# Cached keys in a phase of their own, and masks, results and top-k steps moved around the prompt attention

**Trace summary.** How to read it: one execution, slowest core, us unless ns; L and a number is a source line. 1 busy time by engine, 2 the same in 40 slices (tenths; PEclk the granted TensorE clock), 3 DMA queues, 4 the chain that set the end, 5 groups by cost and what they waited for, 6 DMA issues and landing times.

```text
span 1808.9 us, 28267 instructions
## 1 busy us (share of the span) xinstructions
PE 1648.6 (91%) x11966; PEld 1525.3 (84%) x11966; DVE 545.2 (30%) x1036; ACT 536.8 (30%) x679; POOL 549.2 (30%) x206
## 2 busy tenths in 40 slices
PE   6887898767889999999988988999998999999996
PEld 5846766544889999999988878778898999999996
DVE  5279835321131101011122676223433111001113
ACT  4342234211233332222234423110333333222231
POOL 5312303111243333334335443000333433333330
PEclk8868957588889999999998998675998999999998
DMA  5313100143112222322222210005322222222221
GB/s 153 113 47 116 46 1 1 37 149 122 66 47 94 93 76 77 104 89 65 73 92 70 65 53 25 1 1 166 125 71 70 73 90 70 93 93 93 67 73 49
DMA packets 116835, 135.98 MB, mean 75 GB/s; under 512 B 5848, under 2 KB 111594, under 8 KB 114705
## 3 DMA queue, kind: packets, MB, share of 16 engines
q1 hardware_dynamic: 112949, 113.91, 20.1%
q0 software_dynamic: 3456, 20.97, 3.3%
q10 hardware_dynamic: 356, 0.03, 0.0%
HBM read 127.14 MB, written 7.94 MB: 75 GB/s over the span
## 4 chain that ended last, share of the span: by engine, by line
PE 81%; DVE 8%; issue 4%; ACT 3%; DMA 2%; POOL 1%; SPq 0%; DVEq 0%; ACTq 0%; POOLq 0%
PE PS L1761 61%; PE PS L1991 2%; PE PS L1961 2%; PE PS L2244 2%; PE PS L2281 2%; PE PS L2242 1%; PE PS L1847 1%; DVE SC L1278 1%; DVE M L1272 1%; PE PS L2056 1%; PE PS L2276 1%; PE PS L2096 1%; PE PS L2260 1%; PE PS L2210 1%; PE PS L1789 1%
## 5 line engine op out<-in xcount | busy, mean ns | idle before, releaser
L1761 PE MATMUL PS<-HHI,WHI 128*128 128x280 f32 x2304 | 646.6, 298 | 21.6 <-DVE HLO L1200 10.8
L1761 PE MATMUL PS<-HLO,WHI 128*128 128x280 f32 x2304 | 641.6, 295 | 0.0
L598 POOL TENSOR_TENSOR WLO<-RAW,WHI 128x2048 fp32r<-128x2048 f32 (+2 forms) x89 | 365.4, 4106 | 781.5 <-ACT WHI L797 591.9
L1761 PE MATMUL PS<-HHI,WLO 128*128 128x280 f32 x2304 | 489.7, 295 | 0.0
L1761 PEld LDWEIGHTS PS<-HHI,WHI 128*128 128x128 f32 x2304 | 443.5, 192 | 26.9 <-issue 17.5
L1761 PEld LDWEIGHTS PS<-HLO,WHI 128*128 128x128 f32 x2304 | 443.0, 192 | 0.0
L1761 PEld LDWEIGHTS PS<-HHI,WLO 128*128 128x128 f32 x2304 | 373.4, 192 | 0.0
L797 ACT ACTIVATE WHI<-RAW 128x2048 fp32r<-128x2048 f32 x87 | 166.1, 1910 | 148.5 <-PE PS L1761 145.9
L1761 PE MATMUL PS<-ALO,WHI 128*128 128x280 f32 x704 | 192.8, 291 | 0.0
L1761 PE MATMUL PS<-AHI,WHI 128*128 128x280 f32 x704 | 192.8, 291 | 0.0
L1536 DVE TENSOR_TENSOR AT<-PS,SG 128x560 f32<-128x560 f32 x44 | 32.6, 742 | 472.7 <-PE PS L1761 472.7
(11 more groups left out here) (300 smaller groups left out, 1747.7 us busy)
## 6 DMA issues: line engine op xcount, KB each, us to landing
RAW<-in_ffn_w_gate SPq DMA_DIRECT2D x22, 1024.0 KB, 5.3
RAW<-in_ffn_w_up SPq DMA_DIRECT2D x22, 1024.0 KB, 5.2
RAW<-in_ffn_w_down SPq DMA_DIRECT2D x16, 768.0 KB, 4.4
RAW<-in_w_in_odd SPq DMA_DIRECT2D x12, 1024.0 KB, 5.3
RAW<-in_ffn_w_down SPq DMA_DIRECT2D x16, 640.0 KB, 4.2
RAW<-in_w_in_even SPq DMA_DIRECT2D x7, 1024.0 KB, 5.2
RAW<-in_w_out_even SPq DMA_DIRECT2D x4, 1024.0 KB, 5.4
SIN<-in_state_gla SPq DMA_DIRECT2D x8, 512.0 KB, 4.1
```

Of the source, the lines that this page charges most:

```text
L598: pool.tensor_tensor(WLO[:, par, 0:kc, :], RAW[:, par, 0:kc, :], WHI[:, par, 0:kc, :].bitcast(F32), ALU.subtract).then_inc(lo_done, 1)
L1761: ins = pe.matmul(acc[a][:, half, 0:HALF], w[:, slot, k, c0:c0 + P], x[:, k0 + k, HALF * half:HALF * half + HALF], start=first and n == 0 ...
```

**Timings so far.**

| | us |
|---|---|
| three runs | 1805.01, 1816.82, 1835.91 |
| median | 1816.82 |
| profiled execution | 1810.73 |
| its span in the trace | 1808.9 |
| TensorE busy in it | 1648.6 (91%) |

**Task.**

```python
# indexer: which keys a row may look at
s = einsum('bthd,bsd->bths', qi, kidx)              # 8 indexer heads
score = einsum('bths,bth->bts', relu(s), wi)        # + causal mask
_, idx = top_k(score, topk)
# attention over those keys alone, 8 heads, 2 key/value heads
logits = einsum('btkgd,btjkd->btkgj', q, k_sel) * 64 ** -0.5
o = einsum('btkgj,btjkd->btkgd', softmax(masked logits), v_sel)
```

**Modification.**

- **A key phase.** Between the GEMM and the prompt attention TensorE takes 32 steps, one for each quarter of a sequence's cached keys: four transposes (`k_turn`) and a product of 32 columns by 512 keys (`k_logits`, one sequence at a time). ACT alone copies each turned bank; finished logits of four sequences are copied from PSUM to SBUF (SLM, SLN) at steps 16 and 31. Search rounds 21 to 31 lie in these steps, and the search's mask before the attention.
- **Gathers.** Five slots in place of three (two of them borrowed from NRM and from RAW's second slot). Key gather 0 is issued ahead of the later index gathers; the second slab of `out0` is loaded only after the samples' fourth value product.
- **Slab 5** is rounded inside the relu loop, so its `lo` falls in that stage. Transposes of new keys, values and the pooling prefix go inside the GEMM's tiles. Pooling starts after the key phase, its products one unit later.
- **Prompt attention.** The mask is added by DVE in the operation that also takes the maximum (TENSOR_TENSOR_REDUCE, into PR; the exponential works in place). The mask products, row totals and search steps leave the units. Logits wait for that operation, not for the exponential. The turned result goes to bank 3, which it shares with the pooling product; values no longer wait for the parts of the result before.
- **Sample stage.** What is left: mask products, one TENSOR_TENSOR_REDUCE over 128x2048 for each group, exponential, plain transposes, values, and a result scaled on ACT.

```diff
-POOLED_AT = {2 + 4 * g + 2 * half: (g, half) for g in range(4) for half in range(2)}
+POOLED_AT = {3 + 4 * g + 2 * half: (g, half) for g in range(4) for half in range(2)}
...
+        KV_LOADS = [("k", 0, 3), ("k", 1, 4), ("k", 2, 0), ("k", 3, 1), ("k", 4, 2), ("k", 5, 3), ("k", 6, 4), ("k", 7, 0),
+                    ("v", 0, 1), ("v", 1, 2), ("v", 2, 4), ("v", 3, 0), ("v", 4, 3), ("v", 5, 1), ("v", 6, 2), ("v", 7, 0)]
...
-            load_pair(gemms["out0"], 0)
+            load(gemms["out0"].slab0, t["w_out_even"][0].rearrange("(k p) n -> p k n", p=P)[:, :, 0:256], KC, 256)
...
+            sp.wait_ge(spv, 4)
+            load(gemms["out0"].slab0 + 1, t["w_out_even"][0].rearrange("(k p) n -> p k n", p=P)[:, :, 256:512], KC, 256)
             load_pair(gemms["out0"], 1)
...
+            def cached(kind, b):
+
+                at = [x[2] for x in KV_LOADS if x[:2] == (kind, b)][0]
+                if (kind, b) == ("k", 0):
+                    pool.wait_ge(sc_done, 4 * IH)
+                elif (kind, b) == ("k", 1):
+                    pool.wait_ge(lo_done, 8)
+                elif (kind, b) == ("k", 2):
                     pool.wait_ge(kit_tr, 16)
                     pool.wait_ge(ss_done, 8)
+                elif kind == "k" and b >= 5:
+                    pool.wait_ge(turn_tr, 4 * (b - 5) + 4)
+                elif kind == "v" and b < 4:
+                    pool.wait_ge(turn_tr, 4 * (3, 4, 6, 7)[b] + 4)
+                elif (kind, b) == ("v", 4):
+                    pool.wait_ge(pv_done, len(UNITS))
+                elif kind == "v":
+                    pool.wait_ge(spv, (1, 2, 4)[b - 5])
+                src = t["cache_k" if kind == "k" else "cache_v"][0].rearrange("a (s p) h d -> (a s) (p h d)", s=SUB)
+                pool.indirect_dma_start(KV_SLOTS[at], None, src, bass.IndirectOffsetOnAxis(ap=PIX[:, b:b + 1], axis=0)).then_inc(kv_in[at], 16)
...
+            cached("k", 0)
             for n in range(4, 8):
                 kidx(n)
-            for q in range(3):
-                cached(q)
+            for b in range(2, 5):
+                cached("k", b)
 
             pool.wait_ge(ss_done, 8)
...
+            lo(6)
+            lo(7)
+            cached("k", 1)
+            for b in range(5, 8):
+                cached("k", b)
+            for i in range(1, NRB):
+                m, nk = blk(i)
+                pool.wait_ge(nm_ready, i)
+                v = NM[0:m, i, RB * i:RB * i + m]
+                pool.affine_select(out=v, in_=v, pattern=[[-1, m]], compare_op=ALU.is_ge, fill=NEG, base=0, channel_multiplier=1).then_inc(nm_final, 1)
+            for b in range(4):
+                cached("v", b)
             pool.wait_ge(acc_free[0], 8)
...
             pool.wait_ge(sp_ready, 1)
-            pool.wait_ge(comb_done, 10)
+            pool.wait_ge(klog, 32)
...
+            for b in range(4, 8):
+                cached("v", b)
+            pool.wait_ge(sexp, 2)
...
+                    if n == 4:
+                        hi(5)
...
+            for x in range(32):
+                act.wait_ge(turn_tr, x + 1)
+                if x >= 4:
+                    act.wait_ge(klog, x - 3)
+                act.activation(KTC[:, x % 4, :], PS[:, 5 + x % 2, :], ACT.Copy).then_inc(turn_ev, 1)
+                if x in (16, 31):
+                    g = x // 31
+                    for c in range(5):
+                        act.wait_ge(klog, min(16 * g + 13 + c, 16 * g + 16))
+                        if c < 4:
+                            act.activation(SLM[g][:, c, :], PS[:, c, :], ACT.Copy).then_inc(sl_ev, 1)
+                        else:
+                            act.activation(SLN[:, g, :], PS[:, 4, 0:NS], ACT.Copy).then_inc(sl_ev, 1)
...
+                if n >= 2:
+                    dve.wait_ge(pt_tr, n - 1)
+                if p == 0:
+                    dve.wait_ge(nm_final, i + 1)
                 if head is None:
-                    dve.tensor_reduce(ST[0:m, 0, 2 * n:2 * n + 2], PS[0:m, bank:bank + 2, 0:nk], AX.X, ALU.max, negate=True).then_inc(mx_ready, 1)
+                    for x in range(2):
+                        ins = dve.tensor_tensor_reduce(PR[0:m, n % 2, x, 0:nk], PS[0:m, bank + x, 0:nk], NM[0:m, i, 0:nk],
+                                                       -1.0, 3.0e38, ALU.add, ALU.min, ST[0:m, 0, 2 * n + x:2 * n + x + 1])
                 else:
-                    dve.tensor_reduce(ST[0:m, 0, 2 * n + head:2 * n + head + 1], PS[0:m, bank:bank + 2, 0:nk // 2], AX.XY, ALU.max, negate=True).then_inc(mx_ready, 1)
+                    halves_of = lambda ap: ap.rearrange("p (a n) -> p a n", a=2)
+                    ins = dve.tensor_tensor_reduce(halves_of(PR[0:m, n % 2, head, 0:nk]), PS[0:m, bank:bank + 2, 0:nk // 2], halves_of(NM[0:m, i, 0:nk]),
+                                                   -1.0, 3.0e38, ALU.add, ALU.min, ST[0:m, 0, 2 * n + head:2 * n + head + 1])
...
+            for r in range(SEEK_EARLY, 32):
+                seek_round(r)
+            seek_update(31)
+            for r in range(6):
+                sample_mask(r)
...
+            def sample_max(g):
+
+                dve.wait_ge(slg_mask, g + 1)
+                dve.tensor_tensor_reduce(SLM[g][:, :, :], SLM[g][:, :, :], PS[:, 0:4, :], -1.0, 3.0e38, ALU.add, ALU.min, STS[:, g, 0:1]).then_inc(smx, 1)
+                dve.tensor_tensor_reduce(SLN[:, g, :], SLN[:, g, :], PS[:, 4, 0:NS], -1.0, 3.0e38, ALU.add, ALU.min, STS[:, g, 1:2]).then_inc(smx, 1)
+                dve.wait_ge(smx, 3 * g + 2)
+                dve.tensor_tensor(STS[:, g, 2:3], STS[:, g, 0:1], STS[:, g, 1:2], ALU.min).then_inc(smx, 1)
+
...
+                    if tile < 6:
+                        kv_rows(tile)
+                    elif tile == 6:
+                        pe.wait_ge(in_pool, 32)
+                        pe.wait_ge(comb_evac, 3)
+                        for g in range(4):
+                            ins = pe.transpose(PS[:, 6, 120 * g:120 * g + 120], SPN[:, P * g:P * g + P], ident(120))
+                        ins.then_inc(ue_tr, 1)
...
+            def k_turn(x):
+
+                b, c = divmod(x, 4)
+                if c == 0:
+                    loaded("k", b)
+                if x >= 2:
+                    pe.wait_ge(turn_ev, x - 1)
+                for j in range(4):
+                    ins = pe.transpose(PS[:, 5 + x % 2, P * j:P * j + P], cached_rows("k", b, 4 * c + j), ident(P))
+                ins.then_inc(turn_tr, 1)
+
+            def k_logits(x):
+
+                b, c = divmod(x, 4)
+                rows = slice(32 * (b % 4), 32 * (b % 4) + 32)
+                lhs = QBD[:, b, :, :].rearrange("p k n -> p (k n)")
+                pe.wait_ge(turn_ev, x + 1)
+                if b >= 4:
+                    pe.wait_ge(sl_ev, c + 1 if c < 3 else 5)
+                if c == 3:
+                    pe.matmul(PS[rows, 4, 0:NS], lhs, KT[:, LP:R], start=True, stop=True)
+                pe.matmul(PS[rows, c, :], lhs, KTC[:, x % 4, :], start=True, stop=True).then_inc(klog, 1)
...
+            pe.wait_ge(qbd_ready, 9)
+            k_turn(0)
+            for x in range(32):
+                if x + 1 < 32:
+                    k_turn(x + 1)
+                if x % 2 and x >= 9:
+                    row_total(SEEK_EARLY + (x - 9) // 2)
+                k_logits(x)
+            row_total(33)
+            pe.wait_ge(sl_ev, 10)
+            pe.wait_ge(turn_ev, 32)
...
-                    pe.wait_ge(exp_done, s - 1)
-                if p == 0:
-                    pe.wait_ge(nm_final, i + 1)
+                    pe.wait_ge(mx_ready, s - 1)
...
                     lo = 64 * x
                     keys = KT if (2 * p + x) // GRP == x else KX
-                    pe.matmul(PS[0:m, b, 0:ks.stop - ks.start], QT[lo:lo + 64, p, RB * i:RB * i + m], keys[lo:lo + 64, ks], start=True, stop=False)
-                for x, b, ks in parts:
-                    ins = pe.matmul(PS[0:m, b, 0:ks.stop - ks.start], IDB[0:m, 0:m], NM[0:m, i, ks], start=False, stop=True)
+                    ins = pe.matmul(PS[0:m, b, 0:ks.stop - ks.start], QT[lo:lo + 64, p, RB * i:RB * i + m], keys[lo:lo + 64, ks], start=True, stop=True)
...
-                    pe.wait_ge(olo, n)
+                    pe.wait_ge(o_rows, 2 * n)
...
+                shared = sum(x < n + 1 for x in POOLED_AT)
+                if shared:
+                    pe.wait_ge(ylo, shared)
+                pe.transpose(PS[:, 3, 0:m], ORW[0:m, :, :].rearrange("p x d -> p (x d)"), ident(m)).then_inc(o_tr, 1)
...
-                if 2 * g + half:
-                    pe.wait_ge(ylo, 2 * g + half)
+                pe.wait_ge(olo, POOLED_UNIT[2 * g + half])
...
             logits(0)
+            pe.wait_ge(tks, SEEK_STEPS)
             logits(1)
...
+            sample_masks(0)
+            sample_masks(1)
+            for g in range(2):
+                sample_flips(g)
+                sample_values(4 * g)
+                sample_values(4 * g + 2)
+                sample_turn(g)
```

(71 more changed lines are left out.)

396 lines of the change are left out of this document (139 added, 257 removed).

**Forecast.** TensorE, 81% of the chain that ended last, was taken as the bound. Stage by stage, `out0`'s first product moved from 465.3 to 433.2, so 1810.7 less 32.1 gave 1778.6, say 1779; range 1753 to 1808.

**After the run.** New time over old: 0.9697, so faster.

The changed kernel takes 1757.07 us (median of four runs, 1749.97 to 1759.94), 0.9697 of the time before (95% interval 0.9624 to 0.977; the ratio leaves out the two slow runs of the kernel before, 1835.91 and 1836.18). Its profiled execution took 1749.97 against 1810.73 before: 60.8 us less, where the prediction's sum had 32.1.

A forecast was written before the change was run, and what follows sets the result against it.

The forecast's parts named there:

- rival C: More gain: no hold in the relu loop, or block 4 at the high clock after the key phase; 1759, chance 0.18.
- GEMM: Its end moves from 213.8 to about 222.0 (+8.2), with 2.4 for the 22 transposes moved inside.
- The hold in the relu loop: VectorE's accumulation with two SBUF inputs held 4.6 us by GpSimd's slab 5 subtraction, stopping TensorE too.
- Key phase: New TensorE stage after the GEMM: 32 steps of 1.29, plus changes and ends, 53 us (49 to 58).
- Rival A: The key phase runs at 1.2 GHz and its 41.3 double: 1820, no change, chance 0.12.
- To the first flip: From the key phase's end to the first flip: 10 us, where 14.8 had followed the GEMM.
- block 4's term: Prompt attention: two mask products and a row total leave each unit, 1.47, four times, -6.
- Blocks 2 to 0: Prompt attention: waits for the normalized result shrink to 4.8 and products leave, -16.
- The fused operation: Mask addition and maximum on VectorE, priced like a sum with one PSUM input, 1.33 ns an element.
- rival B: The fused operation runs at the scan's rate, 4.5 ns more an element: +62, 1841, slower, chance 0.06.
- Sample stage: Falls from 111.7 to 46 as turned keys, logits and late gathers leave.
- rival D: Gathers v5 to v7 or the bank result and pooling share stop TensorE: +12 to +15, 1792, chance 0.06.

The follow-up runs named there:

- the paired kernel: The changed kernel with the key phase's products made side by side again, two sequences at a time: 1746.61 us, ratio 0.9598.
- the first kernel: The changed kernel with a one-column product put between the two heads' logits in units 1 to 3 of block 4: 1785.07 us.
- the fourth kernel: The kernel before, with both heads' logits next to each other and their mask products behind them in block 4: 1802.01 us against 1817.84.
- derived kernels: The changed kernel with a one-column product between heads, mask products back behind both heads, or mask products in the old order: 1785.07, 1763.49, 1771.65 us.
- the last one: The changed kernel with paired key products, earlier pooling product, search operand in PSUM, later sample-mask copies and slab 5 rounded in the GEMM: 1729.47 us, ratio 0.947.

**Why the prediction was right or wrong.**

The measured time lies in the range, but the likeliest class was wrong: 0.55 was on no change, and it is faster by 3%. The sum, 1779, and its own range from 1765 up were too slow; the time is inside the stated range only through the room left for rival C, whose reasons the runs refute, so that much is luck. Point by point:

1. **GEMM.** The hold in the relu loop was right. GpSimd's subtraction, and VectorE's accumulation (minimum, median, maximum):

```profile
81.91 4.50 POOL L585 TENSOR_TENSOR WLO<-RAW,WHI 128x2048 fp32r<-128x2048 f32 x1 [9.28 <-ACT WHI L793]
...
L1291 DVE SCALAR_TENSOR_TENSOR SC<-RL,WIR,SC x28: 450/684/4540, 77.5 to 116.0; 112x224 f32<-112x224 f32 x7, 112x336 f32<-112x336 f32 x7, 112x448 f32<-112x448 f32 x7, 80x528 f32<-80x528 f32 x7
```

The held step took 4.54, so 4.1 more than its usual 0.45, where 4.6 more was forecast. The loop ended 4.0 later, not 5.3, but it had also begun 0.75 earlier: it grew by about 4.8, so the 1.9 us of `hi` cost about the 0.7 that was forecast. The 22 transposes took 3.8 in the timeline where 2.4 was said, and the GEMM ended at 219.07 for 222.0. What was missed is that the GEMM itself varies, by 4.7 us, with where the search meets the subtractions; its search steps were held before the change too, for 2.60 and 3.06.

2. **Key phase.** 52.3 for 53. TensorE's timeline of one step:

```profile
222.36 0.66 PE L1979 MATMUL PS<-CA,KNN 128*128 128x128 f32 x4
222.94 1.05 PE L1992 MATMUL PS<-KTC,QBD 128*32 128x512 f32 x2
223.92 0.66 PE L1979 MATMUL PS<-CA,KNN 128*128 128x128 f32 x4
```

A step is 1.56 (222.36 to 223.92): 1.29 forecast, and 0.27 for two changes of shape, 0.14 each where 0.1 was taken. In the paired kernel a step of eight transposes and a pair of products takes 2.00 for work of 1.72, again 0.14 a change. The Trainium skill (TensorEngine Tiling (Array Packing), "Key Properties") says that a change of tiling mode drains TensorE; the trace agrees, at a price of 0.14 us here. The giving up of pairs, priced at 13.8, measured 15.5. Rival A did not come: clock 1.00 throughout.

3. **To the first flip.** 10.65 for 10, with GpSimd's pooling holding the mask's sums (1.49 and 1.15 in place of 0.78) as forecast.

4. **Attention: the step that failed is block 4's term.** The prediction took two mask products and a row total out of each unit, 1.47, and left the rest, the heads' logits and the clock, as it was. For a unit that stays so the price was right: the first kernel, with the heads apart, has a block 4 of 33.9, or 32.4 without the added products, for 33 forecast. But the logits had been serialized by the product between them, as the first and the fourth kernel show; and without it and the mask products the block reached the high clock. That term was -6; it measured -19.9, of which the overlap is about 5 and the clock about 8. Rival C had the high clock, and its 14 us, but on grounds that the experiments refute: not the key phase ahead, which ran before all derived kernels, but what is in the units. Blocks 2 to 0 gave 7 more than forecast, and the clock goes with it: they ran at 1.00, 0.85 and 0.50, before at 0.68, 0.50 and 0.50. In the trace of the paired kernel, where the clock fell back, they took nearly what was forecast, 48.9 for 49.3:

```profile
306.90:355.80 48.90, 41.25 (x209) 30.34 (x207) 18.53 (x85) 20.36 (x55) 16.12 (x12) 0.61 0.00 1
```

5. **The fused operation** was priced right; rival B did not come. Its groups in after:

```profile
L1423 DVE CUSTOM_DVE_ANT_0 PR<-PS,NM 80x528 f32<-80x528 f32 x8 | 5.3, 699 | 5.8 <-PE PS L2031 5.8
...
L1482 DVE CUSTOM_DVE_ANT_0 SLM<-SLM,PS 128x2048 f32<-128x2048 f32 x2 | 4.6, 2288 | 7.8 <-PE PS L2104 7.8
```

0.70 for 528 columns and 2.29 for 2048: the rate of a sum, not of a scan.

6. **Sample stage.** 40.2 for 46. No gather is late, so the first half of rival D did not come. Values took 8.0 a group where 10 was forecast, all at the high clock, and flips 5.2 in place of 8. The other half, the bank that result and pooling share, did in part: it costs 1.0 to 1.5 in eight units of the attention, 9.2 in all, where the sum had at most 4 and rival D 12 to 15.

**What to carry to other kernels.**

Before a product is priced as it stands in the trace, look at what stands between it and its neighbour: here two products on different halves of the array overlapped only where they were adjacent, and reordering alone brought 7 us in block 4 of the kernel before. A stage that is all TensorE at the low clock has two prices, and an edit that lifts it to the other can be worth more than the products it removes (here about 8 against about 3); put that case in as its own term, with the stage's length at both levels. And a tiny VectorE step with two SBUF operands on the path to TensorE deserves one of them in PSUM where GpSimd subtracts beside it: here the longest such step fell from 4.53 us to 0.16.

**What was not expected of the hardware.**

Two edits that bring 5.4 and about 3 us alone bring 16.3 together, since only with both the granted clock of the stage was 0.91 and not 0.52 to 0.54; one added product of one column in a unit, which also kept the heads apart, kept it at 0.52. What the clock follows there stays open. Executions of one kernel differ by 10 us (the changed one) to 22 us (the last one); between the two traces of the changed kernel the GEMM makes 4.7 us of 7.8, and it starts from a step of one element a partition that is held beside slab 6 for 2.04 in the one and for 4.53 in the other, with the clock falling behind the longer.
